# x tile 0 first and in halves, first weight parts on another queue, statistics matmuls dealt out

## The diff under test

The first tile of x goes out first, in two halves. The parameters and the first two weight units are issued from ScalarE's queue, the latter each in a part of 256 columns (all that x tiles 0 and 1 need) and a rest. hi and lo parts of these pieces are made one by one. The squares of a tile are made and added two tiles later. The own-token copy x_tok moves from ScalarE to GpSimd. Each of the ten statistics matmuls stands behind one product of the last tile. `key_unit(0)` stands ahead of `rstd_rows`.

```diff
@@ -156,6 +156,13 @@
     _at += _w
 N_PARAMS = _at
 WARM_UP = 24
+LATE_SQUARE = 2
+FIRST = 2 * P
+
+
+def x_count(k):
+
+    return k + 2
 PREP_STEPS = 17
 
 
@@ -295,6 +302,8 @@
         par_loaded, eye_loaded, alibi_loaded, gate_b_loaded, x_own_loaded, g_post_loaded = (
             sem("par_loaded"), sem("eye_loaded"), sem("alibi_loaded"), sem("gate_b_loaded"), sem("x_own_loaded"),
             sem("g_post_loaded"))
+        w_first = [sem("w_first0"), sem("w_first1")]
+        wf_hi_made, wf_lo_made, x_half = sem("wf_hi_made"), sem("wf_lo_made"), sem("x_half")
         zeroed, prep_act, prep_dve = sem("zeroed"), sem("prep_act"), sem("prep_dve")
         row_made, x_tok_made = sem("row_made"), sem("x_tok_made")
         x_hi_made, x_lo_made, squared, summed, stat_mm, dev_made, rstd_made = (
@@ -372,13 +381,14 @@
                 src = wg_d[i] if name == "gate" else w_d[W_ROW[n]]
                 sync.dma_start(raw_of(n), shaped(src, n)).then_inc(w_loaded[RAW_SLOT[n]], 16)
 
-            sync.dma_start(par[:], par_d).then_inc(par_loaded, 16)
-            for k in range(KD):
+            for half in range(2):
+                c = slice(half * 512, (half + 1) * 512)
+                sync.dma_start(x_raw[:, 0, c], x_d[0][:, c]).then_inc(x_loaded[0] if half else x_half, 16)
+            for k in range(1, KD):
                 if k >= XS:
-                    sync.wait_ge(x_lo_made, k - XS + 1)
+                    sync.wait_ge(x_lo_made, x_count(k - XS))
                     sync.wait_ge(squared, k - XS + 1)
-                if k < 2:
-                    weights(k)
+                    sync.wait_ge(x_tok_made, k - XS + 1)
                 sync.dma_start(x_raw[:, k % XS, :], x_d[k]).then_inc(x_loaded[k], 16)
             for n in range(2, N_UNITS):
                 weights(n)
@@ -408,7 +418,14 @@
 
             nc.gpsimd.memset(ones[:], 1.0).then_inc(zeroed, 1)
             nc.gpsimd.memset(u_raw[:, 0:TAPS - 1], 0.0).then_inc(zeroed, 1)
-            pool.dma_start(eye[:], eye_d).then_inc(eye_loaded, 16)
+            pool.wait_ge(par_loaded, 16)
+            for k in range(KD):
+                pool.wait_ge(x_loaded[k], 16)
+                nc.gpsimd.tensor_scalar(x_tok[:, k, :], x_raw[:, k % XS, O:W], col("g_pre_mix", k), None, ALU.mult)\
+                    .then_inc(x_tok_made, 1)
+                if k == 1:
+                    pool.dma_start(eye[:], eye_d).then_inc(eye_loaded, 16)
+            pool.wait_ge(x_tok_made, KD)
 
             for j in range(KR - 2):
                 mix(j)
@@ -434,32 +451,43 @@
                 else:
                     pe.wait_ge(w_lo_made, SPLITS[n + 1])
 
-            def statistics():
-
-                pe.wait_ge(summed, KD - 1)
-                tiles = [(c * OWN, OWN) for c in range(W // OWN)] + [(W - KEYS, P), (W - CH, CH)]
-                for a, (t, rows) in enumerate(tiles):
-                    last = mm(ps[0:rows, 4, 2 * a:2 * a + 2], acc[:, t:t + rows], ones[:, 0:2], start=True, stop=True)
-                last.then_inc(stat_mm, 1)
+            tiles_of_stats = [(c * OWN, OWN) for c in range(W // OWN)] + [(W - KEYS, P), (W - CH, CH)]
+
+            def statistic(a):
+
+                t, rows = tiles_of_stats[a]
+                last = mm(ps[0:rows, 4, 2 * a:2 * a + 2], acc[:, t:t + rows], ones[:, 0:2], start=True, stop=True)
+                if a == len(tiles_of_stats) - 1:
+                    last.then_inc(stat_mm, 1)
 
             def in_proj(tiles):
 
+                stats = 0
                 for k in range(KD):
                     if k == KD - 1 and 0 in tiles:
-                        statistics()
+                        pe.wait_ge(summed, KD - 1)
                     for s in tiles:
                         n, bank = U["u", s], 2 if s == 1 else 0
                         if k == 0:
+                            if s < 2:
+                                pe.wait_ge(wf_lo_made, s + 1)
+                            else:
+                                split_ready(n)
+                                pe.wait_ge(u_out, s if s > 2 else 1)
+                        if k == 2 and s < 2:
                             split_ready(n)
-                            if s >= 2:
-                                pe.wait_ge(u_out, s if s > 2 else 1)
-                        if s == 0:
-                            pe.wait_ge(x_lo_made, k + 1)
+                        if s == 0 and k:
+                            pe.wait_ge(x_lo_made, x_count(k))
                         c = slice(k * P, (k + 1) * P)
                         for i, (w, x) in enumerate(((hi_of(n), x_hi), (hi_of(n), x_lo), (lo_of(n), x_hi))):
                             for b in range(HB):
+                                if s == 0 and k == 0 and i < 2:
+                                    pe.wait_ge(x_lo_made if i else x_hi_made, b + 1)
                                 last = mm(ps[:, bank + b, :], w[:, c], x[:, k, b * 512:(b + 1) * 512],
                                           start=(k == 0 and i == 0), stop=(k == KD - 1 and i == 2))
+                                if 0 in tiles and k == KD - 1 and stats < len(tiles_of_stats):
+                                    statistic(stats)
+                                    stats += 1
                         if k == KD - 1:
                             last.then_inc(unit_done, 1)
 
@@ -675,9 +703,9 @@
                 mm(ps[:, 4, 0:P], ones[:], ones[:], start=True, stop=True)
 
             in_proj((0, 1))
+            key_unit(0)
             rstd_rows()
-            for i in range(2):
-                key_unit(i)
+            key_unit(1)
             pe.wait_ge(row_made, 1)
             for i in range(2):
                 value_unit(i)
@@ -788,10 +816,15 @@
                     fn(shaped(hi_of(n)[:, c], n), raw_of(n), ACT.Copy).then_inc(w_hi_made, 1)
                 split[0] = max(split[0], end)
 
-            def x_in(k):
-                act.wait_ge(x_loaded[k], 16)
-                fn(x_hi[:, k, :], x_raw[:, k % XS, :], ACT.Copy, scale=col("g_pre_mix", k)).then_inc(x_hi_made, 1)
-                fn(x_tok[:, k, :], x_raw[:, k % XS, O:W], ACT.Copy, scale=col("g_pre_mix", k)).then_inc(x_tok_made, 1)
+            def first_hi(n, c, ready, signal):
+                act.wait_ge(*ready)
+                fn(w_hi[:, n, c], w_raw[:, n, c], ACT.Copy).then_inc(signal, 1)
+
+            def x_in(k, c=slice(0, W), landed=None):
+                act.wait_ge(landed or x_loaded[k], 16)
+                fn(x_hi[:, k, c], x_raw[:, k % XS, c], ACT.Copy, scale=col("g_pre_mix", k)).then_inc(x_hi_made, 1)
+
+            def square(k):
                 if k > SQ:
                     act.wait_ge(summed, k - SQ)
                 fn(sq[:, k % SQ, :] if k else acc[:], x_raw[:, k % XS, :], ACT.Square).then_inc(squared, 1)
@@ -942,14 +975,30 @@
                     act.wait_ge(f_made, b - 1)
                 fn(f_sg[:, b % 2, :], ps[:, 2 + b % 2, 0:2 * P], ACT.Silu, scale=norm[:, 1:2]).then_inc(sg_made, 1)
 
+            a, z = slice(0, FIRST), slice(FIRST, UC)
+            act.dma_start(par[:], par_d).then_inc(par_loaded, 16)
+            for n in range(2):
+                act.dma_start(w_raw[:, n, a], w_d[W_ROW[n]][:, a]).then_inc(w_first[n], 16)
+            for n in range(2):
+                act.dma_start(w_raw[:, n, z], w_d[W_ROW[n]][:, z]).then_inc(w_loaded[n], 16)
             act.wait_ge(par_loaded, 16)
             lam = col("lam", 0, KR)
             fn(sp[:, 0, :], lam, ACT.Abs).then_inc(prep_act, 1)
             act.wait_ge(prep_act, 1)
             fn(sp[:, 1, :], sp[:, 0, :], ACT.Exp, scale=-1.0).then_inc(prep_act, 1)
-            for k in range(KD):
-                hi_upto(min(k + 1, 2))
+            first_hi(0, a, (w_first[0], 16), wf_hi_made)
+            x_in(0, slice(0, 512), x_half)
+            x_in(0, slice(512, W))
+            first_hi(1, a, (w_first[1], 16), wf_hi_made)
+            x_in(1)
+            first_hi(0, z, (w_loaded[0], 16), w_hi_made)
+            first_hi(1, z, (w_loaded[1], 16), w_hi_made)
+            split[0] = 2
+            for k in range(2, KD):
                 x_in(k)
+                square(k - LATE_SQUARE)
+            for k in range(KD - LATE_SQUARE, KD):
+                square(k)
             act.wait_ge(zeroed, 1)
             fn(table[:], ones[:, 0:1], ACT.Sqrt).then_inc(table_set, 1)
             hi_upto(U["k", 1] + 1)
@@ -1057,9 +1106,13 @@
                         nc.vector.tensor_copy(hi, rd(lo)).then_inc(w_stacked, 1)
                 split[0] = max(split[0], end)
 
-            def x_in(k):
-                dve.wait_ge(x_hi_made, k + 1)
-                stt(x_lo[:, k, :], x_raw[:, k % XS, :], col("g_pre_mix", k), rd(x_hi[:, k, :]), ALU.mult, ALU.subtract)\
+            def first_lo(n, c, ready, signal):
+                dve.wait_ge(*ready)
+                tt(w_lo[:, n, c], w_raw[:, n, c], rd(w_hi[:, n, c]), ALU.subtract).then_inc(signal, 1)
+
+            def x_in(k, c=slice(0, W), half=1):
```

(21 more changed lines are left out.)

## The computation

```python
def rms_norm(x, g):
    y = x * lax.rsqrt(jnp.mean(x * x, axis=-1, keepdims=True) + RMS_EPS)
    return y * g

h = rms_norm(x, norm_pre_mix)
proj = h @ w_in                     # [u | y | q | k | v | gate_lru | gate_attn]
u = causal_conv4(u) + conv_b        # D_RNN = 1280 channels
r, i = sigmoid(blockwise(u, w_rg) + b_rg), sigmoid(blockwise(u, w_ig) + b_ig)
log_a = -8 * r * softplus(-lru_lambda)
h_t = a * h_(t-1) + sqrt(-expm1(2 * log_a)) * (i * u)
lru_out = h * gelu(y)
attn_out = sliding_window_attention(q, k, v, sinks)      # 16 heads, 4 kv heads, 128 keys, ALiBi
merged = sig(g_lru) * (lru_out @ w_lru_br) + sig(g_attn) * (attn_out @ w_attn_br)
x = x + rms_norm(merged @ w_out, norm_post_mix)
x = x + rms_norm(swiglu(rms_norm(x, norm_pre_ffn)), norm_post_ffn)   # D_FF = 2816
```

## Baseline

| | |
|---|---|
| time, median of 3 runs | 438.22 us (437.85 to 438.73) |
| time of the profiled execution | 436.37 us |
| its span, slowest core | 434.4 us (all cores 429.6 to 434.4) |
| busy: PE, DVE, ACT, POOL | 92%, 82%, 70%, 4% |
| all transfers, 0 to 5, 5 to 10, 10 to 15 us | 47, 288, 323 GB/s |
| granted clock, 0 to 5, 5 to 10, 10 to 15 us | 1.00, 1.00, 0.72 |
| first u_raw on VectorE begins | 43.12 us |

### Its profile

One profiled execution on the slowest core, in us unless ns is written; L12 is line 12 of the kernel. 1 busy time (PEld: TensorE's weight loads), 2 busy tenths in 40 slices (PEclk: granted clock), 3 DMA queues, 4 the chain that ended last, 5 costly groups with the idle time before them and its releaser, 6 DMA issues.

```text
span 434.4 us, 4867 instructions; the slowest of 8 cores (429.6 to 434.4 us)
## 1 busy us (share of the span) xinstructions
PE 399.1 (92%) x1744; PEld 313.4 (72%) x1744; DVE 355.3 (82%) x397; ACT 306.2 (70%) x387; POOL 19.5 (4%) x43
## 2 busy tenths in 40 slices
PE   7899999999999999897594999999969999999994
PEld 6688987888888888686473655678757888887772
DVE  1797998789898988989845489998988989987883
ACT  3994448786868778696854785775778777677673
POOL 1000010020001100020200000000000000000000
PEclk9898999999999999999867999999986999999998
DMA  7854244753636245564995269959999999999961
GB/s 180 282 178 145 75 131 137 181 139 92 156 111 181 84 122 141 150 183 163 226 338 180 73 177 274 336 212 263 327 325 340 316 322 340 335 332 315 328 226 48
DMA packets 27464, 91.94 MB, mean 212 GB/s; under 512 B 3296, under 2 KB 5344, under 8 KB 26800
## 3 DMA queue, kind: packets, MB, share of 16 engines
q1 hardware_dynamic: 24976, 80.81, 59.5%
q0 software_dynamic: 2464, 10.82, 9.3%
HBM read 84.54 MB, written 0.52 MB: 196 GB/s over the span
## 4 chain that ended last, share of the span: by engine, by line
PE 33%; DVE 26%; DMA 17%; ACT 16%; issue 7%; SPq 0%; DVEq 0%; ACTq 0%
DMA f_raw<-w_units 12%; DVE uc L1121 8%; PE ps L461 6%; PE ps L495 6%; PE ps L497 5%; PE ps L496 5%; PE ps L507 5%; DVE g_i L1147 4%; PE ps L490 3%; DMA w_raw<-w_units 3%; ACT uc L814 3%; DVE u_raw L1114 2%; ACT L851 2%; DVE g_i L1136 2%; ACT g_r L846 2%
## 5 line engine op out<-in xcount | busy, mean ns | idle before, releaser
L1052 DVE TENSOR_TENSOR x_lo<-f_raw,x_hi 128x1024 fp32r<-128x1024 f32 x66 | 78.6, 1222 | 10.6 <-ACT x_hi L788 10.2
L788 ACT ACTIVATE x_hi<-f_raw 128x1024 fp32r<-128x1024 f32 x66 | 67.4, 1055 | 12.9 <-DMA f_raw<-w_units 12.9
L788 ACT ACTIVATE w_hi<-w_raw 128x1024 fp32r<-128x1024 f32 (+1 forms) x50 | 48.7, 982 | 27.6 <-DMA w_raw<-w_units 20.2
L1052 DVE TENSOR_TENSOR w_lo<-w_raw,w_hi 128x1024 fp32r<-128x1024 f32 (+1 forms) x50 | 56.6, 1134 | 12.7 <-ACT w_hi L788 12.7
L461 PE MATMUL ps<-x_hi,w_hi 128*128 128x512 f32 x160 | 50.9, 399 | 4.0 <-DVE x_lo L1062 4.0
L461 PE MATMUL ps<-x_lo,w_hi 128*128 128x512 f32 x160 | 50.8, 399 | 0.0
L461 PE MATMUL ps<-x_hi,w_lo 128*128 128x512 f32 x160 | 50.7, 399 | 0.0
L1121 DVE SCALAR_TENSOR_TENSOR uc<-u_raw,par,uc 128x1024 f32<-128x1024 f32 x30 | 38.6, 1285 | 2.8 <-ACT uc L814 2.1
L461 PEld LDWEIGHTS ps<-x_hi,w_hi 128*128 128x128 f32 x160 | 30.5, 192 | 11.1 <-issue 4.2
L495 PE MATMUL ps<-x_hi,h_hi 128*128 128x512 f32 x88 | 36.9, 420 | 0.9 <-DVE h_lo L1343 0.9
L490 PE MATMUL ps<-uc_hl,w_hi 128*128 128x512 f32 x80 | 25.0, 439 | 13.7 <-issue 6.9
(11 more groups left out here) (224 smaller groups left out, 821.2 us busy)
## 6 DMA issues: line engine op xcount, KB each, us to landing
f_raw<-w_units SPq DMA_DIRECT2D x67, 512.0 KB, 13.5
w_raw<-w_units SPq DMA_DIRECT2D x51, 512.0 KB, 5.2
b_raw<-w_units SPq DMA_DIRECT2D x15, 512.0 KB, 8.1
x_raw<-x_t SPq DMA_DIRECT2D x8, 512.0 KB, 9.2
mix_hl<-uc_hl POOLq DMA_DIRECT2D x8, 512.0 KB, 7.6
w_raw<-w_gates SPq DMA_DIRECT2D x8, 256.0 KB, 2.6
xl_f<-w_units SPq DMA_DIRECT2D x4, 512.0 KB, 10.1
mix_hl<-uc_hl POOLq DMA_DIRECT2D x12, 128.0 KB, 4.4
```

What stands on the lines that cost most here:

```text
L788: fn(shaped(hi_of(n)[:, c], n), raw_of(n), ACT.Copy).then_inc(w_hi_made, 1)
L1052: tt(shaped(lo_of(n)[:, c], n), raw_of(n), shaped(rd(hi_of(n)[:, c]), n), ALU.subtract).then_inc(w_lo_made, 1)
```

## Measured

Change in run time: +1.1%.

The changed kernel took 443.02 us (median of 4 runs, 441.69 to 443.43) against 438.04 us for the kernel before: ratio 1.0113, 95% interval 1.0094 to 1.0133. It is 5.0 us slower. Ratios and intervals here use only the runs in which neither half of the chip was slowed, so a cost given in us is the ratio less one, of 438 us, and can differ a little from the difference of the medians.

What follows compares the result with a forecast made beforehand. TensorE, starting late, was taken as the limit before 43 us and in the loop. Of about 3 us gained there, 2.4 us were to reach the end: 435.8 us, range 433.3 to 438.2.

Steps and rivals of the forecast that it cites:

- was to gain 3 us: Before the row sums: TensorE's products end near 36.7 us instead of 40.04, a gain of about 3 us.
- TensorE's first product near 8.7 us: Kernel start: first product right behind the warm-up, near 8.7 us instead of 12.77, 4 us earlier.
- One stop of about 2 us between x tiles 0 and 1, then full pace: First stage: tile 1 lands near 11 us, its low part near 13.5 us; TensorE stands about 2 us before it.
- The sums of squares end near 31.5 us: VectorE before the last tile: about 18 us of work owed after 13.5 us, so sums end near 31.5 us.
- The last tile with the dealt-out statistics takes 5 us and keeps the clock: Last x tile: products plus twenty dealt-out passes cost 2.75 + 2.27 = 5 us; the granted clock should stay high.
- A later u_raw costs nothing, because TensorE was busy 20.00 of 20 us in the loop: Loop: TensorE is the limit, 20.00 of 20 us busy against VectorE's 17.85, so an unmoved first u_raw costs nothing.
- The first u_raw follows the row sums, so only key_unit(0), 2.8 us, makes it later: Before the loop: first u_raw at 36.7 + 2.8 + 1.9 against 41.9 us, so it hardly moves.
- The way to the other side: Late tiles: products end near 40 us, row sums 2.8 us later, VectorE's chain leads, 440.0 us; slower given 0.07.

Runs made afterwards that it cites:

- both repairs: Changed kernel with weight rests issued between x tiles 1 and 2, and squares and adds at their old places: 439.35 us against 437.83, ratio 1.0028.

## Review

### Why the prediction was wrong

It forecast 435.8 us (433.3 to 438.2), faster; measured were 443.02 us, slower by 5.0 us. The main cause: the early half of the change (the new order of the transfers, weight parts and squares) was put in an order in which ScalarE and the x buffers wait. The sums of squares ended at 35.1 us in place of 31.6 us (means of eight cores), and VectorE's first u_raw, from which the chain of the loop starts, began at 47.0 us in place of 42.0. TensorE, which was to gain 3 us, began the row sums 5.3 us later, 2.5 us of it lost and 2.8 us key_unit(0). With the weight rests issued between x tiles 1 and 2 and the squares back at their old places, everything else left as changed, the sums ended at 31.7 us and the kernel took 439.35 us against 437.83 for the kernel before on the same chip: 3.7 of the 5.0 us were gone (ratio 1.0028 in place of 1.0113). The second cause is the late half (the dealt-out statistics and key_unit(0) ahead of the row sums): alone in the kernel before, it made the first u_raw 2.3 us later and cost 2.7 us.

- **TensorE's first product near 8.7 us.** Right: 8.2 to 9.0 us on the eight cores, 12.0 us on average before.
- **One stop of about 2 us between x tiles 0 and 1, then full pace.** Wrong. For tile 1 TensorE stood 0.4 us at most; the stop came before tile 2, was 2.8 to 4.3 us, and some 3 us at the 0.50 clock followed it. I had counted the 768 KB of weight rests as bytes but not asked when they would be whole, nor what stands behind them in ScalarE's program. On the slowest core they were issued from 2.14 us on, while the first x tiles were being queued from 0.73 us on, and the second landed for 15.49 us, while tile 2 had been taken by GpSimd at 12.00 us. The Trainium skill, DMA: Bandwidth & Descriptors, Issuing engines are not separate DMA queues, says that transfers started by different engines run on the same 16 DMA engines and interleave. This trace agrees: from a queue of their own the rests still landed among the x tiles, at 13.03 and 15.49 us.
- **The sums of squares end near 31.5 us.** This step failed by 3.5 us. The amount of VectorE's work was about right (18 us forecast; 17.6 us from 13.5 us to the end of the sums on the slowest core), but it had to wait. The square of tile k frees the buffer of tile k + 5; made two tiles later, and with tile 2 itself late, it held the last tile back until 28.9 us (26.4 before, mean start of its x_hi), with squares and adds still owed behind it. With the squares alone put back that tile came at 26.2 us and the sums ended at 33.1 us, with the rests alone moved at 26.0 and 32.3 us, with both at 24.9 and 31.7 us.
- **The last tile with the dealt-out statistics takes 5 us and keeps the clock.** About right on seven of eight cores (35.06 to 40.53 us on core 7, at 1.00), wrong on core 2, the slowest: there the clock fell to 0.50 and the same work took 8.7 us (35.80 to 44.54 us). A stop before it matters, but not alone: of the changed kernel's cores, core 2 had stood 1.38 us, core 0 1.26 us, and core 0 kept 1.00. With the rests alone moved TensorE stood 1.3 to 2.2 us, and all eight cores fell to 0.50, for some 10 us on core 0, though TensorE was busy 4.00 of every 4.00 us after the stop; with both repairs it stood under 0.3 us on every core and all stayed at 1.00. With the statistics in one block ahead of the last tile the clock fell without a stop too: with the early half alone cores 1 to 3 had no stop over 0.2 us there and fell to 0.50. The Trainium skill, TensorE: Matmul & The Clock Gate, HAM oscillation — how this bites in real kernels, says that a wait for data between bursts of matmuls, 3 to 5 us in its example, lets the clock fall, so that the next burst starts cold. The stop before tile 2 agrees (2.8 to 4.3 us, and 0.50 behind it on all eight cores); before the last tile 1.3 to 2.2 us were enough with the rests moved, and 1.26 us were not on core 0 of the changed kernel.
- **A later u_raw costs nothing, because TensorE was busy 20.00 of 20 us in the loop.** Wrong, and it was the step that the sum hung on. A fully busy row says that TensorE has no room for more, not that it alone sets the pace. With the two late parts alone in the kernel before, TensorE's products ended 0.2 us earlier and u_raw began 2.3 us later, and the time rose by 2.7 us. TensorE lost it at the first gate products, where it stood 1.2 to 2.4 us for what comes of u_raw (0 to 0.9 us in the kernel before); the row of 125 to 145 us lies behind that stop and cannot show it.
- **The first u_raw follows the row sums, so only key_unit(0), 2.8 us, makes it later.** The prediction put the first u_raw at the end of the row sums and left out VectorE's own work. From the start of rstd_diag, the operand of the row sums, VectorE needs 5.8 us (rstd_diag, a low part of weights, small operations on parameters) until it can begin u_raw. With the statistics dealt out over the last tile, rstd_diag starts only when the products are nearly done: at 38.5 us in place of 35.5 with the two late parts alone. Row sums behind key_unit(0) take just as long, so the two paths end together (u_raw begins within 0.1 us of VectorE's last small operation on seven of the changed kernel's cores). With key_unit(0) behind the row sums, on the two cores whose row sums kept their clock, u_raw still waited 1.0 and 1.5 us for VectorE's own program after rstd_row was whole. By these traces dealing out the statistics makes u_raw late even without key_unit(0); no run had it alone.

What a later u_raw costs can be read from seven kernels. "TensorE's delay" is the change in the start of the row sums, less 2.8 us (24 products of 0.118 us at full clock) where key_unit(0) has been done by then; the tenth u_raw begins some 154 us after the first; the time is the ratio less one, of 438 us. All in us, against the kernel before:

| kernel | TensorE's delay | first u_raw | tenth u_raw | time (interval) |
|---|---|---|---|---|
| the change | +2.5 | +5.0 | +5.4 | +5.0 (4.1 to 5.8) |
| rests moved alone | +3.5 | +6.0 | +5.6 | +5.2 (3.3 to 7.1) |
| squares back alone | +1.0 | +3.6 | +3.8 | +4.1 (2.3 to 6.0) |
| the change, key_unit(0) behind the row sums | +3.0 | +4.3 | +4.5 | +5.0 (none) |
| late half on the kernel before | -0.2 | +2.3 | +1.9 | +2.7 (0.8 to 4.5) |
| both repairs | -1.4 | +1.1 | +1.8 | +1.2 (0.1 to 2.4) |
| early half alone | +3.1 | +3.4 | +3.4 | +4.8 (3.4 to 6.3) |

The shift of u_raw lies within the interval of the time, at its edge for the last row; TensorE's delay lies outside in five of the six that have one. From the first u_raw to the tenth the shift stays, within 0.7 us. So the chain that begins with u_raw and runs through the convolution, the gates and the scan on VectorE and ScalarE sets the pace of the loop as much as TensorE does, and a delay at its first link is not made up. It is also why the early start brought nothing even when repaired: with both repairs TensorE was 1.4 us ahead of the kernel before, but stood 2.4 to 3.2 us at the first gate products; the sums ended at the same 31.7 us, and the dealt-out statistics and key_unit(0) stood between them and u_raw. The way to the other side that the prediction named, a chain led by VectorE at 440.0 us, had this mechanism; it was too small by 3 us and was given too little chance.

What stays open: for the kernels with one repair, with key_unit(0) behind the row sums and with the late half alone, the first stage was read on another chip than the kernel before's. The price of the late half was not split: neither the dealt-out statistics nor key_unit(0) ahead of the row sums was tried alone in the kernel before, and by the traces each would do for most of it. Behind the loop the delay of a single core is not passed on whole: core 2 of the changed kernel began its tenth u_raw 5.1 us after core 0 and ended 1.4 us after it, so the means of eight cores only stand in for what the slowest core does. That the early half alone is as slow as the whole change is not explained: its profiled execution was the fastest of its four (440.65 us), and the intervals leave 1 to 2 us unaccounted for either way.

### What to carry to other kernels

Before work is moved forward, write down for each engine, in the order of its program, when its next operand is whole: a part that is split off and sent later must not stand in the program ahead of data that lands first, and work that is put off must not hold a buffer that a transfer waits for. An engine that is 100% busy doesn't set the pace alone; look for the first link of the chain that ends last, follow every engine's own program up to it, and see whether the change makes it earlier or later. Where two paths to it end together, taking one away gains nothing. Starting TensorE early, to let it stand later, can cost more than it brings, as the clock often fell behind a stop here.

### What the runs showed of the hardware that was not expected

- The clock did not come back soon when TensorE went on with mixed work after a stop: at 0.50 from about 34 to 43 us on core 0 of the kernel with the rests alone moved, with TensorE busy all the while on 512-column products, two-column statistics and 256-column key products.
- GpSimd's copy with a factor, 128x128 float32, took 0.60 us at best and 2.24 us at worst (median 0.88 us) on core 2 of the changed kernel, up to 2.73 us on others, as far as spans on GpSimd can be trusted; ScalarE had done it in 0.39 us. The longest on core 2, at 22.29 us, ran beside VectorE's x_lo and adds, each with two inputs, of which the x_lo then took 1.31 us in place of 1.28. No idle time in the trace ends on the copy.
- One kernel took 444.96 us on one chip and 437.83 us on another, with mean clocks of some 0.92 against 0.97; on the first, two cores had stretches at 0.81 (24 to 38 us of the kernel with the late half alone).
